# The third tile's first norm of layer 1, placed within the last twelve expert slots of layer 0

## What was changed

The two stages of tile 2's norm, `norm("x", 1, 1)[:2]`, go to the end of the list that is spread among the slots of layer 0. That list now takes six slots more, and six slots run alone behind it instead of twelve. Tile 3's two stages, `norm("x", 1, 1)[2:]`, stay behind slot 511.

```diff
     spread([st for k in range(MODS) for st in [("msum", 1, k - 1)] * (k > 0) + [("mod", 1, k)]] + [("msum", 1, MODS - 1)] + norm("x", 1, 0)
-           + parts("mk", 2, 1, 0) + parts("mv", 4, 1, 0) + [("mg", 1, 0)], 2 * E - 113 - 12)
-    gathers(12)
-
-    walk += norm("x", 1, 1) + [(n, 1, 1) for n in (
+           + parts("mk", 2, 1, 0) + parts("mv", 4, 1, 0) + [("mg", 1, 0)] + norm("x", 1, 1)[:2], 2 * E - 113 - 6)
+    gathers(6)
+
+    walk += norm("x", 1, 1)[2:] + [(n, 1, 1) for n in (
         "mg", "logf", "mq0", "gatesum", "mk0", "turnsum", "mv0", "mv1", "mv2", "sel0", "score0", "decay0", "mv3",
```

## The program it belongs to

```python
for i in range(DEPTH):                      # DEPTH = 2
    sh1l, sc1l, g1l, sh2l, sc2l, g2l = jnp.split(mod_l, N_MOD, axis=-1)
    hl = modulate(x, sh1l, sc1l)            # layer_norm(x) * (1 + scale) + shift
    hc = modulate(ctx, sh1c, sc1c)
    yc, yl = mixer(hc, hl, ...)             # layer 1: h @ w_in, gates, mLSTM both ways
    x = layer_norm(ALPHA * x + g1l * yl, ln1_g[i], ln1_b[i])
    x = layer_norm(ALPHA * x + g2l * peer(modulate(x, sh2l, sc2l), ...), ln2_g[i], ln2_b[i])
    ...                                     # ctx likewise, in layer 0 alone

def peer(h, ...):                           # per block of 128 tokens
    act = jax.nn.gelu(jnp.einsum('thed,td->the', u_tab[eid], xb), approximate=False)
    return jnp.einsum('the,thed->td', g * act, v_tab[eid])
```

## Baseline

| | |
|---|---|
| device time, median of 3 runs | 2832.72 us (2830.65 to 2833.89) |
| the profiled execution | 2833.37 us, span 2831.6 us |
| TensorE matmul busy | 2237.1 us (79%) |
| VectorE busy | 1700.5 us (60%) |
| ScalarE busy | 958.1 us (34%) |
| GpSimd busy | 941.5 us (33%) |
| DMA | 969.94 MB, mean 343 GB/s |
| chain that ended last | PE 26%, DMA 17%, DVE 13%, issue 5% |

### One profiled run, no edit

The page is one execution under the profiler, slowest core; times in us unless marked ns, Lnnn a source line. Parts: engine busy times, 40 slices in busy tenths (PEclk is TensorE's granted clock), DMA queues, the critical chain, the costliest instruction groups (busy, mean ns, idle before and its releaser), DMA issues.

```text
span 2831.6 us, 26708 instructions
## 1 busy us (share of the span) xinstructions
PE 2237.1 (79%) x7056; PEld 1176.9 (42%) x7056; DVE 1700.5 (60%) x4313; ACT 958.1 (34%) x2762; POOL 941.5 (33%) x772
## 2 busy tenths in 40 slices
PE   5767588799688979888877779968866888778886
PEld 3526354355233535344332235546654443323222
DVE  1644567966777466767854454444445677675555
ACT  1111223543455343333433243322202334443333
POOL 0000223433343333444443334410003344446663
PEclk8767799999899989999899999979988999999999
DMA  6344889999889989999999999942339899999997
GB/s 249 139 164 179 341 314 347 368 404 397 314 349 372 388 350 392 365 427 423 414 418 427 427 427 418 425 185 78 118 144 371 326 407 425 416 394 424 427 427 325
DMA packets 138902, 969.94 MB, mean 343 GB/s; under 512 B 17288, under 2 KB 17800, under 8 KB 23440
## 3 DMA queue, kind: packets, MB, share of 16 engines
q0 software_dynamic: 110592, 805.36, 69.6%
q1 hardware_dynamic: 28192, 163.19, 15.3%
HBM read 967.34 MB, written 1.15 MB: 342 GB/s over the span
## 4 chain that ended last, share of the span: by engine, by line
PE 26%; DMA 17%; DVE 13%; issue 5%; POOL 4%; ACT 3%; POOLq 0%; DVEq 0%; ACTq 0%; SPq 0%
DMA ring<-in_uv,rows_idx 16%; PE expert_sum L910 14%; PE bank L754 10%; POOL ring L730 4%; DVE ring L1547 3%; ACT diag L1106 1%; DVE arena L1518 1%; DVE arena L1521 1%; DVE arena L1523 1%; DVE stats L1215 1%; ACT wexp L1103 1%; PE bank L762 1%; ACT L1008 0%; DMA w<-in_ml_w_out 0%; DMA rows<-mod_d 0%
## 5 line engine op out<-in xcount | busy, mean ns | idle before, releaser
L910 PE MATMUL expert_sum<-ring,diag 128*128 128x512 f32 x3072 | 1494.5, 634 | 417.5 <-ACT diag L1106 398.6
L730 POOL DMA_INDIRECT ring<-in_uv,rows_idx x768 | 941.3, 1226 | 1859.4 <-PE expert_sum L910 909.5
L1547 DVE CUSTOM_DVE_ANT_0 ring<-ring,h 128x1024 f32<-128x1024 f32 x768 | 923.0, 1224 | 520.5 <-DMA ring<-in_uv,rows_idx 510.3
L910 PEld LDWEIGHTS expert_sum<-ring,diag 128*128 128x128 f32 x3072 | 586.4, 200 | 1281.4 <-ACT diag L1106 651.9
L1101 ACT ACTIVATE gel<-dots 128x1 f32<-128x1 f32 x768 | 153.9, 200 | 1072.3 <-DVE dots L1547 1071.2
L1106 ACT ACTIVATE diag<-con,wexp 128x128 f32<-128x128 f32 x768 | 308.4, 402 | 25.2
L754 PE MATMUL bank<-ht,w 128*128 128x256 f32 x1088 | 243.7, 383 | 2.4 <-DVEq L1666 1.4
L1103 ACT ACTIVATE wexp<-gel,gates 128x1 f32<-128x1 f32 x768 | 226.1, 294 | 38.1
L754 PE MATMUL bank<-w,ht 128*128 128x256 f32 x960 | 221.6, 393 | 10.2 <-DMA w<-in_ml_w_out 4.7
L754 PEld LDWEIGHTS bank<-ht,w 128*128 128x128 f32 x1088 | 209.0, 192 | 43.3 <-issue 15.6
L754 PEld LDWEIGHTS bank<-w,ht 128*128 128x128 f32 x960 | 189.4, 198 | 44.5 <-issue 17.6
(11 more groups left out here) (158 smaller groups left out, 1314.6 us busy)
## 6 DMA issues: line engine op xcount, KB each, us to landing
w<-in_w_mod SPq DMA_DIRECT2D x48, 1024.0 KB, 8.8
w<-in_w_q SPq DMA_DIRECT2D x28, 1024.0 KB, 6.8
w<-in_ml_w_in SPq DMA_DIRECT2D x18, 1024.0 KB, 4.9
w<-in_ab_w_in SPq DMA_DIRECT2D x14, 1024.0 KB, 6.7
w<-in_ab_w_out SPq DMA_DIRECT2D x12, 1024.0 KB, 8.0
ring<-in_uv,rows_idx POOLq DMA_INDIRECT x768, 11.2
w<-in_ml_w_out SPq DMA_DIRECT2D x8, 1024.0 KB, 5.6
rows<-mod_d SPq DMA_DIRECT2D x14, 512.0 KB, 7.5
```

What stands on the lines that cost most here:

```text
L730: pool.indirect_dma_start(out=ring[:, j % RING, :], out_offset=None, in_=a[f"uv{l}"][:, :], in_offset=bass.IndirectOffsetOnAxis(ap=rows_id ...
L910: mm = pe.matmul(expert_sum[:, c * 512:(c + 1) * 512], diag[:, j % NDIAG, :], ring[:, j, D + c * 512:D + (c + 1) * 512], start=(first and ...
L1547: dve.tensor_tensor_reduce(out=r, in0=r, in1=h[:, t, :], scale=1.0, scalar=0.0, op0=ALU.mult, op1=ALU.add, accum_out=dots[:, b:b + 1]).the ...
```

## Measured

The edit hardly moved the run time (-0.3%).

| | before | after |
|---|---|---|
| device time, median of 11 runs | 2831.46 us (2830.65 to 2838.49) | 2822.79 us (2819.14 to 2828.13) |
| ratio | | 0.997, 95% interval 0.9961 to 0.9979 |
| the profiled execution, span | 2831.6 us | 2821.1 us |

The kernel is 8.67 us faster between the medians, 0.30%. The profiled executions lie 10.5 us apart, more than either the prediction or the medians.

A forecast was written before the change was run, and what follows sets the result against it. Row gathers were taken to bound layer 0's last slots, a serial VectorE chain the stretch behind them. About 6.3 us removed, at most 1 us later in the slots, net about 6: 2832.7 - 6.0 = 2826.7 us, range 2823.8 to 2830.0.

The forecast's parts named there:

- The term of this stretch, the tail: Behind layer 0's last slot, up to the gate matmuls: tile 2's norm leaves the serial VectorE chain, about 6.3 us less.
- That the slots absorb what was moved: Layer 0's last slots: about 5.7 us of VectorE work and two 1.28 us table loads delay the last product at most 1 us.
- The strongest way to slower: Slots 500 to 503 held up, last gathers late, none of 8.3 us absorbed against 6.3 removed: 2834.7 us; slower given 0.04.
- That the clock's return may lag and give part back: TensorE's return from 1.2 to 2.4 GHz, behind the gate matmuls' start, may lag their earlier start by one or two us.
- the starting point of the sum and the spread around it: Whole kernel: 2832.7 us before, less a net gain of about 6 us, with a range of 2823.8 to 2830.0 us.

## Looking back

### Why the prediction missed the time though the mechanism was right

**The main cause.** The kernel became faster because the norm of tile 2 left the serial VectorE chain between the last expert slot of layer 0 and layer 1's gate projection. From the last slot product to the gate matmuls it took 27.71 us before and 21.41 us after, 6.30 us less. With VectorE's passes over tile 2 done a second time at the old place this stretch grew by 5.07 us and the kernel took 2828.98 us instead of the changed kernel's 2824.55 in the same set. With the move alone, every other stage at its old slot, it took 2824.33 us against 2830.80 before.

**The term of this stretch, the tail: right.** The forecast was 5.69 us from the earlier statistics of tile 3 and about 0.6 us from the square root, which no longer waits for the copies of the other tile's transposes, 6.3 us together; 6.30 us was measured.

**That the slots absorb what was moved: right.** The forecast let the last product start at most 1 us later. The norm's passes and the two table loads, all between the products of slots 499 and 502, held up a few products, and the last gather was issued 2.16 us later relative to the last product. Yet from the product of slot 499 to that of slot 511 it took 29.43 us in both kernels, and the last product waited 1.21 us for its row, as it had waited 1.20 us before; the transfer engines, which set the pace, stood at a share of 1.01 between 1840 and 1850 us. The strongest way to slower, that 5.7 us of VectorE passes and 2.6 us of table loads delay the end of the slots by 8.3 us, did not come about.

The Trainium skill, "ScalarE: Activation LUTs", section "What ACT_TABLE_LOAD costs", puts a switch to another set at about 1283 ns for the load and 1380 ns more for a drain. The load agrees with this trace (1.28 us); the drain does not show here. The square root starts 1.29 us after the start of its load (1834.64 to 1835.93) and the GELU 1.30 us after its own, which starts 0.02 us behind the end of the square root. The measurement decides.

**That the clock's return may lag and give part back: not seen.** A lag of one or two us had been allowed. In the first pair of traces the clock came back 11.3 us behind the start of the gate matmuls instead of 10.8, and the stretch from the gate matmuls to the transposes of the gate sums grew by 0.22 us. In a second pair of traces of the same two kernels that stretch was 28.75 us before and 28.67 us after, so the 0.22 us are scatter as far as these traces tell.

**The step that failed: the starting point of the sum and the spread around it.** The forecast took 2832.7 us, the median of three runs, as the point to subtract 6.0 us from, and 2823.8 us as the lower end, 2.9 us below its sum of 2826.7. The three runs lay within 3.2 us of each other; 35 runs of the same kernel lay between 2823.45 and 2836.54 us. The starting point was 1.3 to 2.6 us high: 2831.46 us in the 11 runs beside the change, 2830.80 and 2830.14 in later sets. And the sum had no term for the scatter of parts that the change does not touch, which moves even medians: the changed kernel came to 2822.79 us in one set of 11 runs and to 2824.55 in another. Of the 3.9 us between 2826.7 and 2822.79, 1.3 are the starting point (2832.72 - 2831.46) and the other 2.7 the difference between 8.67 us measured and 6.0 forecast.

**Those 2.7 us are not the change's, as far as the runs can tell.** The changed kernel run again gained 6.25 us (ratio 0.9979, 0.997 to 0.9988), and at 2824.55 us it lay within the forecast range; that one set falls inside it and the other outside is, as far as the runs tell, chance. The interval of the first comparison, 0.9961 to 0.9979, holds 6.3 us too (a ratio of 0.9978), near its edge. The one other thing the change did, moving five stages one slot ahead, brought nothing that shows: 2824.55 us with it, 2824.33 without, and 2829.23 with it alone against 2830.80 before. And the early start that the trace after seemed to show, 4.30 us ahead of the first slot, is no effect of the edit: in a second execution of the unchanged kernel the first slot product came at 300.88 us instead of 307.06. The interval of the second comparison reaches to 8.5 us, so a true extra gain of up to about 2 us would be hidden in this scatter; that stays open.

### What to carry to other kernels

Work of a serial stretch between two phases, if its inputs are ready earlier, can go into a phase bound by transfers: it is worth its full time in the chain (here 5.69 us, and 0.6 us of a wait behind another engine's copies) and costs nothing while the slack behind it suffices to catch up; here VectorE needed three slots, TensorE was done three slots before the end, and the twelve slots took 29.43 us with and without it. Ahead of a forecast of 0.2%, look at how far executions of one kernel lie apart: the three times given here spanned 3.2 us, and 35 runs of that kernel spanned 13. When two traces are compared, take the difference segment by segment, and put nothing down to the change that appears in instructions ahead of it.

### What had not been expected of the hardware

Executions differ by several us in stretches of the same instructions. On one chip, the first slot product of four kernels that are the same up to there started between 301.98 and 304.97 us. Of the unchanged kernel it started at 307.06 us in one trace and at 300.88 in another, for which it is not on record whether they come from one chip. The granted clock took different courses in those two. The same 48 matmuls of layer 0 in the one, then in the other, each with a window that lies within them:

```profile
244.45 13.55 PE L754 MATMUL bank<-w,ht 128*128 128x256 f32 x48 [2.88 <-DMA w<-in_ab_w_out]
...
246.00:252.00 6.00, 6.00 (x19) 4.90 (x18) 1.30 (x6) 0.20 (x1) 0.00 (x0) 0.63 0.38 158
```

```profile
242.60 10.60 PE L754 MATMUL bank<-w,ht 128*128 128x256 f32 x48 [3.13 <-DMA w<-in_ab_w_out]
...
246.00:252.00 6.00, 6.00 (x30) 5.28 (x29) 5.47 (x8) 0.00 (x0) 0.00 (x0) 1.00 0.76 238
```

The matmuls took 13.55 us where the clock stood at a mean of 0.63 in the window, that is at 1.2 GHz for most of it, and 10.60 us where it stood at 2.4 GHz all through it. These 2.95 us are nearly half of the 6.18 us between the two starts. That the clock's course makes the rest of it too is likely, but these rows do not show it. The Trainium skill, "TensorE: Matmul & The Clock Gate", section "What's actually happening", says that the number of matmuls run at the lower clock varies from run to run of the same kernel, which the different courses in these two traces agree with.
